# Five modulation chunks moved from the attention stage to the feed-forward stage of a two-block transformer kernel

### What does this kernel compute?

```python
def first_block(x, mem, ...):
    for l in range(DEPTH):
        y = hybrid_mixer(x, positions, w_in[l], ...)      # 24 heads, 6 chunks of gates
        x = layer_norm(alpha * x + y, ln_mix_g[l], ln_mix_b[l])
        y = memory_cross_attention(x, mem, xa_w_q[l], xa_w_kv[l], xa_w_o[l])
        x = layer_norm(alpha * x + y, ln_xa_g[l], ln_xa_b[l])
        y = swiglu_ffn(x, ffn_w_gu[l], ffn_w_down[l])
        x = layer_norm(alpha * x + y, ln_ffn_g[l], ln_ffn_b[l])

def second_block(x, c, ctx, c_ctx, ada_w, ada_b, ...):
    for l in range(DEPTH):
        mod_lat = (silu(c) @ ada_w[l] + ada_b[l])[:, None, :]
        mod_ctx = silu(c_ctx) @ ada_w[l] + ada_b[l]
        sh1, sc1, g1, sh2, sc2, g2 = jnp.split(mod_lat, 6, axis=-1)
        ...
```

### What does the change do?

In each layer of the first block, the five modulation chunks (0 to 4) leave the attention stage. There the six gate chunks follow each other, and the 24 heads are laid over 48 units, all dense, instead of 68: the first eight heads keep one unit before their transposes and two before their values, the other sixteen have one or none before the transposes and one before the values. In the feed-forward stage, each of the five rounds of two gate-up chunks gets one modulation chunk of four units, between the first pair of down units and the second gate-up chunk; its column products come after the second unit of that gate-up chunk. The modulation chunk takes a half of `lin` in turn with the gate-up chunks. The number of units and the arithmetic stay as they were. Left out of the diff: arguments handed through, ScalarE's loop over the gate chunks, and renamed buffer indices.

```diff
@@ -56,18 +56,23 @@
 DIFF_BEFORE_V = [1, 2, 1, 1] * (STEPS // 4)
 
 
-BEFORE_T = [1] * 20 + [0] * 4
-BEFORE_V = [2] * HEADS
+BEFORE_T = [1] * NH + [1, 0] * NH
+BEFORE_V = [2] * NH + [1] * (2 * NH)
 XA_BEFORE_T, XA_BEFORE_V = [1, 1, 1, 1], [2, 2, 2, 0]
 
 
-LATE = (0, (0, 0), (1, 0), 1, (2, 0), (0, 1), 2, (1, 1), (2, 1), 3, 4)
+GATE_CHUNKS = ((0, 0), (1, 0), (2, 0), (0, 1), (1, 1), (2, 1))
+ADA_FFN = (0, 1, 2, 3, 4)
 ADA_XA, ADA_LN_XA, ADA_LN_FFN = (5, 6, 7), (8, 9), (10, 11)
 
 
-def ffn_units(chunk, unit, gu, down):
+def ffn_units(chunk, unit, gu, down, ada=None):
     def gate_up(j):
         chunk(gu, j * CH)
+
+    def modulation(i):
+        if ada is not None:
+            chunk(ada, ADA_FFN[i] * CH)
 
     def down_pair(j):
         for k in (2 * j, 2 * j + 1):
@@ -77,6 +82,7 @@
     for i in range(NCH // 2):
         gate_up(2 * i + 1)
         down_pair(2 * i)
+        modulation(i)
         gate_up(2 * i + 2)
         down_pair(2 * i + 1)
     for half in range(2):
@@ -124,11 +130,8 @@
             unit(ukv[part], ((0, 0), (1, 0)), CH)
         for j in (1, 2):
             chunk(w_in, C_COL + j * CH)
-        for c in LATE:
-            if isinstance(c, tuple):
-                chunk(w_in, GATE_COL + c[0] * D + c[1] * CH)
-            else:
-                chunk(ada, c * CH)
+        for br, d in GATE_CHUNKS:
+            chunk(w_in, GATE_COL + br * D + d * CH)
         for d in range(2):
             for n in range(3):
                 chunk(v["w_branch"][l, n], d * CH, kn=4)
...
@@ -570,7 +573,22 @@
                                    start=True, stop=True)
                 mm.then_inc(inverse_wide, 1)
 
-            def ffn(after=(), context_norm=False):
+            def ffn(after=(), context_norm=False, modulated=False):
+                side, middle = 0, None
+
+                def hidden():
+                    nonlocal side, middle
+                    side = 1 - side
+                    feature_chunk(side, after={1: middle} if middle else ())
+                    middle = None
+
+                def modulation():
+                    nonlocal side, middle
+                    if modulated:
+                        side = 1 - side
+                        run(modulation_units(side))
+                        middle = lambda p=side: modulation_columns(p)
+
                 def down(hp):
                     pe.wait_ge(hid_lo, t.next(hid_lo))
                     for k in range(2):
@@ -588,9 +606,10 @@
                     pe.matmul(aux[:, b, :].rearrange("p (n t) -> p n t", n=8),
                               zero_w[:, 0:1].to_broadcast([P, P]), zero_w[:, :].unsqueeze(1).to_broadcast([P, 8, 64]), start=True, stop=False, skip_group_check=True)
                 for _ in range(NCH // 2):
-                    feature_chunk(1)
+                    hidden()
                     down(0)
-                    feature_chunk(0)
+                    modulation()
+                    hidden()
                     down(1)
                 pe.wait_ge(hid_lo, t.next(hid_lo))
                 for h in range(2):
@@ -720,15 +739,8 @@
                 yield from feature_units(0)
                 yield from token_units(1, after={1: forget_queries})
                 forget_keys(0)
-                middle = lambda: forget_keys(1)
-                for i, c in enumerate(LATE):
-                    p = (i + 1) % 2
-                    if isinstance(c, tuple):
-                        yield from feature_units(p, after={1: middle} if middle else ())
-                        middle = None
-                    else:
-                        yield from modulation_units(p, middle)
-                        middle = lambda p=p: modulation_columns(p)
+                for i in range(len(GATE_CHUNKS)):
+                    yield from feature_units((i + 1) % 2, after={1: lambda: forget_keys(1)} if i == 0 else ())
 
             def memory_scores(h):
                 if h == 0:
@@ -778,12 +790,11 @@
                     transposes(g)
                     advance(fill, BEFORE_V[g])
                     values(g)
-                modulation_columns(1)
                 for d in range(2):
                     for br in range(3):
                         if d == 0:
                             pe.wait_ge(y_lo_done, t.next(y_lo_done, 4))
-                        feature_chunk((3 * d + br) % 2, 4, base=4 * br, src=(br_hi, br_lo))
+                        feature_chunk((3 * d + br + 1) % 2, 4, base=4 * br, src=(br_hi, br_lo))
                 mixer_out()
                 pe.wait_ge(inputs_ready, t.next(inputs_ready))
                 keys = feature_units(0, src=(br_hi, br_lo))
...
@@ -1251,7 +1258,18 @@
                     quarter_hi(3, x[:, quarter(3)])
 
             def ffn(conv, context_norm=False):
-                def hidden(p, units):
+                side = 1
+
+                def modulation():
+                    nonlocal side
+                    if not conv:
+                        side = 1 - side
+                        run(modulation_units(side))
+
+                def hidden(b, units):
+                    nonlocal side
+                    side = 1 - side
+                    p = side
                     hi_parts(units)
                     if conv:
                         act.wait_ge(conv_out, t.next(conv_out))
...
@@ -1675,18 +1695,13 @@
                 yield
                 yield from units(2)
                 forget_tiles(0)
-                middle = lambda: forget_tiles(1)
-                for i, c in enumerate(LATE):
+                for i in range(len(GATE_CHUNKS)):
                     yield from units(1)
                     lo_part()
-                    if middle:
-                        middle()
+                    if i == 0:
+                        forget_tiles(1)
                     yield
                     yield from units(2)
-                    p = (i + 1) % 2
-                    middle = None
-                    if not isinstance(c, tuple):
-                        middle = lambda c=c, p=p: modulation_bias(l, c, p)
 
             def first_layer(l):
                 copy(gb[:, :], par1("b_gate", l, 0, 24)).then_inc(gate_bias, 1)
...
@@ -1817,7 +1831,22 @@
                 settle().then_inc(x_ready, 1)
 
             def ffn(l, conv, context_norm=False):
-                def hidden(p, count, j):
+                side, bias = 1, None
+
+                def modulation(i):
+                    nonlocal side, bias
+                    if not conv:
+                        side = 1 - side
+                        lo_parts(4)
+                        bias = lambda p=side: modulation_bias(l, ADA_FFN[i], p)
+
+                def hidden(b, count, j):
+                    nonlocal side, bias
+                    side = 1 - side
+                    p = side
+                    if bias:
+                        bias()
+                    bias = None
                     if conv:
                         chunk_done(count)
                         w = [par2("ffn_conv", l, 16 * j + 4 * c, 4) for c in range(4)]
...
```

More of the change, by code:

```diff
@@ L144, in stream @@
             chunk(ada, c * CH)
-        ffn_units(chunk, unit, paired["ffn_w_gu"][l], v["ffn_w_down"][l])
+        ffn_units(chunk, unit, paired["ffn_w_gu"][l], v["ffn_w_down"][l], ada)
         for c in ADA_LN_FFN:
@@ L825, in first_layer @@
                     after[2] = lambda: spread_inverse(0)
-                ffn(after, l == L - 1)
+                ffn(after, l == L - 1, True)
                 norm_with_modulation()
@@ L1155, in first_fill @@
                 act.wait_ge(gate_bias, t.next(gate_bias))
-                for i, c in enumerate(LATE):
-                    p = (i + 1) % 2
[L1158 to L1161, removed]
+                for i, (br, d) in enumerate(GATE_CHUNKS):
+                    yield from gate_units((i + 1) % 2, br, d)
             def first_layer(l):
@@ L1262, in hidden @@
                     base = GB if conv else 0
-                    act.activation(zt(base + 8 + 2 * p, 2), src, ACT.Silu).then_inc(glu_ready, 1)
+                    act.activation(zt(base + 8 + 2 * b, 2), src, ACT.Silu).then_inc(glu_ready, 1)
                     act.wait_ge(hid_f32, t.next(hid_f32))
-                    act.activation(br_hi[:, p * CH:(p + 1) * CH], zt(base + 12 + 2 * p, 2), ACT.Copy).then_inc(hid_hi, 1)
+                    act.activation(br_hi[:, b * CH:(b + 1) * CH], zt(base + 12 + 2 * b, 2), ACT.Copy).then_inc(hid_hi, 1)
                 hidden(0, 4)
@@ L1269, in ffn @@
                     hidden(1, 4)
-                    hidden(0, 6)
+                    hi_parts(2)
+                    modulation()
+                    hidden(0, 4)
                     if context_norm and i == NCH // 2 - 1:
@@ L1708, in first_layer @@
                         output_lo(g // 2)
-                modulation_bias(l, LATE[-1], 1)
                 dve.wait_ge(gate_ready, t.next(gate_ready, 6))
@@ L1713, in first_layer @@
                     for br in range(3):
```

(12 more changed lines are left out.)

### What does the profiler show before the change?

The page is one execution under the profiler, slowest core; times in us unless marked ns, Lnnn a source line. Parts: engine busy times, 40 slices in busy tenths (PEclk is TensorE's granted clock), DMA queues, the critical chain, the costliest instruction groups (busy, mean ns, idle before and its releaser), DMA issues.

```text
span 3041.5 us, 51872 instructions
## 1 busy us (share of the span) xinstructions
PE 2924.7 (96%) x21822; PEld 2695.1 (89%) x21822; DVE 1080.1 (36%) x1976; ACT 1516.7 (50%) x1999; POOL 2177.2 (72%) x912
## 2 busy tenths in 40 slices
PE   7998989999999999999999999999999999899998
PEld 7887969989878879989899999878899989789998
DVE  2412412023214232221563433426624343464433
ACT  4666464455665454453564444445544444465443
POOL 6667687886667678886576886665576866557686
PEclk9999999999999989999999999999999999999999
DMA  6445455554445455554344554543354554334454
GB/s 219 140 152 179 148 191 176 182 196 164 152 151 183 164 176 180 186 196 148 132 152 153 179 177 151 189 133 118 126 173 146 187 175 154 124 125 160 152 177 150
DMA packets 136521, 495.39 MB, mean 163 GB/s; under 512 B 15072, under 2 KB 17760, under 8 KB 135136
## 3 DMA queue, kind: packets, MB, share of 16 engines
q1 hardware_dynamic: 131904, 480.53, 47.3%
q10 hardware_dynamic: 4384, 11.54, 1.1%
HBM read 488.86 MB, written 3.15 MB: 162 GB/s over the span
## 4 chain that ended last, share of the span: by engine, by line
PE 83%; ACT 5%; DVE 5%; DVEq 2%; POOL 2%; issue 1%; ACTq 1%; DMA 1%; SPq 0%
PE lin L469 18%; PE lin L470 17%; PE lin L471 17%; PE aux L469 4%; PE aux L471 4%; PE aux L470 4%; PE lin L495 2%; PE lin L496 2%; PE lin L497 2%; PE aux L562 2%; ACT whi L1017 2%; POOL wlo L448 2%; PE aux L909 1%; PE aux L633 1%; PE aux L925 1%
## 5 line engine op out<-in xcount | busy, mean ns | idle before, releaser
L448 POOL TENSOR_TENSOR wlo<-raw,whi 128x1024 fp32r<-128x1024 f32 x908 | 2177.0, 2414 | 850.0 <-ACT whi L1017 849.3
L1017 ACT ACTIVATE whi<-raw 128x1024 fp32r<-128x1024 f32 x908 | 949.7, 1057 | 990.3 <-PE lin L471 731.9
L469 PE MATMUL lin<-in_hi,whi 128*128 128x256 f32 x3968 | 1148.7, 289 | 24.7 <-POOL wlo L448 22.0
L470 PE MATMUL lin<-in_lo,whi 128*128 128x256 f32 x3968 | 1130.2, 285 | 0.0
L471 PE MATMUL lin<-in_hi,wlo 128*128 128x256 f32 x3968 | 1129.6, 285 | 0.0
L469 PEld LDWEIGHTS lin<-in_hi,whi 128*128 128x128 f32 x3968 | 769.2, 194 | 62.6 <-issue 52.7
L470 PEld LDWEIGHTS lin<-in_lo,whi 128*128 128x128 f32 x3968 | 769.6, 194 | 0.6
L471 PEld LDWEIGHTS lin<-in_hi,wlo 128*128 128x128 f32 x3968 | 768.7, 194 | 0.0
L469 PE MATMUL aux<-br_hi,whi 128*128 128x256 f32 x880 | 250.0, 284 | 7.6 <-DVE br_lo L1458 7.6
L471 PE MATMUL aux<-br_hi,wlo 128*128 128x256 f32 x880 | 249.8, 284 | 0.0
L470 PE MATMUL aux<-br_lo,whi 128*128 128x256 f32 x880 | 249.7, 284 | 0.0
(11 more groups left out here) (247 smaller groups left out, 3663.4 us busy)
## 6 DMA issues: line engine op xcount, KB each, us to landing
raw<-in_wstream SPq DMA_DIRECT2D x908, 512.0 KB, 3.3
Z<-in_rel ACTq DMA_DIRECT2D x2, 1536.0 KB, 7.3
Z<-in_mem_t ACTq DMA_DIRECT2D x2, 1024.0 KB, 7.4
kv_store<-Z ACTq DMA_DIRECT2D x2, 1024.0 KB, 6.9
Z<-kv_store ACTq DMA_DIRECT2D x2, 1024.0 KB, 10.8
x<-in_x_t SPq DMA_DIRECT2D x1, 1024.0 KB, 4.8
Z<-in_ctx_t SPq DMA_DIRECT2D x1, 1024.0 KB, 4.8
out_x<-x SPq DMA_DIRECT2D x1, 1024.0 KB, 3.8
```

What stands on the lines that cost most here:

```text
L448: pool.tensor_tensor(wlo[s][:, :], raw[s][:, :], whi[s][:, :].bitcast(F32), ALU.subtract).then_inc(lo_pool, 1)
L469: pe.matmul(out, wh, xh, start=start, stop=False, skip_group_check=True)
L470: pe.matmul(out, wh, xl, start=False, stop=False, skip_group_check=True)
L1017: act.activation(whi[s][:, :], raw[s][:, :], ACT.Copy).then_inc(hi_ready, 1)
```

### What were the times without the change?

| | before |
|---|---|
| median of three runs | 3052.51 us (3045.93 to 3053.8) |
| profiled execution | 3043.33 us, span 3041.5 us |
| TensorE matmuls | 2924.7 us busy, 96% |
| TensorE weight loads | 2695.1 us busy, 89% |
| GpSimd (low parts) | 2177.2 us busy, 72% |
| ScalarE | 1516.7 us busy, 50% |
| VectorE | 1080.1 us busy, 36% |
| granted clock of TensorE, mean | 0.972 of full speed |
| chain that ended last | PE 83%, ACT 5%, DVE 5%, POOL 2% |

### Did it help?

New time over old: 1.0055, so slower.

The changed kernel takes 3065.99 us as the median of nine runs (3051.68 to 3073.07), the kernel before 3049.76 us on the same chip. The ratio is 1.0055 (95% interval 1.0041 to 1.0069), which is about 16.8 us.

The account below looks back on a forecast made before the run. TensorE was taken to set the feed-forward pace, 2.84 us a unit against GpSimd's 2.36. Per layer, 11 us of new waiting less 8 us gained in attention gave +3, +6 in all: 3058 us, range 3032 to 3082.

Parts of the forecast that it names:

- The sign: Whole kernel: a net loss of 3 us per layer, 6 us in all, with a chance of 0.40 for slower.
- The main cause: Feed-forward stage: TensorE uses four light units in 3.7 us, but GpSimd needs 9.4 us for them.
- The work goes over without gain: Both stages: five modulation chunks, 23 us of TensorE per layer, leave the attention stage and return in the feed-forward stage.
- The gain in the attention stage: Attention stage: about half of the probability waits and clock loss goes with dense cover, 8 us per layer gained.
- One premise: Attention stage: a head now has 1.5 units of cover instead of three.
- The waits in the feed-forward stage: Feed-forward stage: with four slots, 2.2 us of waiting per modulation chunk, 11 us per layer.
- the dense units refill the slots before the next burst: Feed-forward stage: dense units behind a modulation chunk refill the four slots before the next chunk.
- The step that was short: Feed-forward stage: waiting of 11 us per layer was the whole extra price, with nothing for a lower clock.
- The other side: Slots absorb most of the burst, attention loses nearly all waits and clock drops: 5 to 10 us per layer gained; faster 0.36.

### Why the prediction held in its main lines, and where a term was short

The forecast was 3058 us, a loss of 6 us, with a chance of 0.40 for a loss; the kernel takes 3065.99 us, a loss of 16.8 us by the ratio. The sign and its cause came out as forecast, the size did not: the loss is nearly three times as large. The sign was also less sure than the sum looks, since +3 us per layer is the difference of two estimates, 11 and 8 us, and an error of 3 us in one of them would have taken it away.

**The main cause.** The moved modulation units are light for TensorE (0.92 us each) but as heavy for GpSimd as any (2.4 us each), and what lies ready in the four slots does not bridge a burst of four: three light units pass, and the fourth waits. In the feed-forward stage GpSimd has little to spare (2.4 of 2.84 us per dense unit). TensorE waits for GpSimd for 11.2 us per layer there, and not at all before. With GpSimd writing an eighth of the columns for these units (0.46 us instead of 2.40) and everything else in place, the ratio to the kernel before falls from 1.0055 to 1.0000; with the units spread one to three dense ones and the same arithmetic, it is 0.9979, and no wait for GpSimd is recorded in the stage.

**The work goes over without gain.** It was said that 23 us of modulation matmuls per layer leave one stage and come back in the other, 46.6 us in all. With the five chunks left out of both stages the kernel takes 2986.49 us where the kernel before takes 3046.3, 60 us less, and by the ratios 76 us less than the changed kernel; the 46.6 us fit inside both numbers. This agrees with the step; the share of the matmuls in the two numbers was not measured alone.

**The gain in the attention stage.** Beyond the moved work 8 us per layer were forecast, from fewer waits and fewer clock drops. The 60 us (53 to 67) leave (60 - 46.6) / 2 = 6.7 us, 3 to 10 us by the interval, so the sum fits. Its parts fit less well. Half of the waits for the copied probabilities was to go, and a quarter went: 8.3 of 10.9 us per layer are left. One premise was too low as well: a head was said to have 1.5 units of cover, which holds for sixteen heads, while all 24 have 48 units, 2 each. For the clock a single stretch says little: from 180 to 200 us it rose from 0.83 to 1.00, but from 240 to 260 us it fell from 1.00 to 0.83. Over all heads of the first layer it was 0.96 before and 0.97 after, and 0.96 again in the kernel without the five chunks, whose attention stage is the same. So how much of the gain is clock and how much cover is not shown.

**The waits in the feed-forward stage.** 2.2 us per chunk and 11 us per layer were forecast from GpSimd's 9.4 us for four units, ScalarE's 1.06 us and four slots. The trace has 0.90 + 1.33 us in the burst at 508 us, and 11.2 us per layer. That the dense units refill the slots before the next burst held too: no burst waits longer than the first. The Trainium skill, in GPSIMD Engine Reference, section 3.1 (Elementwise), gives 4497 ns for an fp32 `tensor_tensor` add of 2048 elements on this engine; half of that, 2.25 us, is an estimate for 1024 elements. The trace's 2.40 us for a subtraction of 128x1024 numbers is close to it.

**The step that was short.** These waits were taken for the whole extra price of the stage, and a lower clock was put at nothing there. By the runs the stage took 76 us, 30 us more than the matmuls that came in, so 15 us per layer and not 11, with 4 us of uncertainty either way by the intervals (the profiled executions with and without the chunks give 18). The trace shows what goes with the waits: behind five of the ten bursts the granted clock fell, behind the first to 0.58 over 4 us. At an estimated 1.7 us each these are 4.3 us per layer. With the bursts left in place and GpSimd's work cut, and with the units spread, the clock was 1.00 over the same rounds in the profiled executions. With 15 in the place of 11, and 6.7 in that of 8, the sum is +8.3 us per layer, 16.6 in all; that this meets the measured loss proves nothing, since both numbers are worked out from the same measured times.

**The other side.** It was named as 5 to 10 us gained per layer if the slots absorb most of the burst. They do not: three units pass and the fourth waits. With the units spread evenly a small gain of 0.21% (0.07 to 0.34) appears, 3040.48 us against 3046.3 us.

**A picture that had to be mended.** After the result it was thought that about 2.8 units lie ready as a burst begins, so that two light units in a row would be free. With two before and two behind the pair of down units the kernel took 3057.46 us, and 8.3 us of waits per layer were left; with single units at one to one with dense ones it took 3047.42 us with 5.9 us left. How many light units adjoin is not all that counts, but how many fall within the time in which GpSimd can catch up: a dense unit returns 2.84 - 2.4 = 0.4 us, a light one costs 2.4 - 0.9 = 1.5 us, so as an estimate each light unit wants three to four dense ones beside it. At one to three no wait for GpSimd was left.

### What carries over to other kernels?

When work is moved beside a stage that looks saturated on one engine, list what each moved piece costs on every engine of its pipeline: a piece that is light on the pacing engine may carry full weight for the one that feeds it. Spread such pieces in the ratio at which the feeder recovers, rather than in one burst or in pairs; here one in four turned a loss of 0.55% into a gain of 0.21%. And price both stages before moving, waits and clock: here the attention stage gave 13 us beyond the moved work in all, and the feed-forward stage took 30.

### What was not expected?

The runs of the changed kernel scatter with the granted clock of the whole execution: 3051.68 us at 0.977 and 3073.07 us at 0.969. The other kernels scatter too: with GpSimd's work on the light units cut, 3036.11 us at 0.978 and 3053.71 us at 0.972. So a profiled execution shows places better than sizes.

All ten bursts of the changed kernel hold TensorE up by the same 0.9 and 1.3 us, yet the clock falls behind five of them only: in the first layer behind the first, third and fourth, in the second layer behind the last two. Why these five is not shown.

With the units spread one to three, TensorE waits 3.6 us per layer for ScalarE's copy of the modulation row. Whether a later place for the column products would give that back was not tried.

With GpSimd's work on the light units cut, a wait of 1.0 us per burst stays, since one slot's refill (ScalarE's copy and a full low part) takes longer than three light units on TensorE. More slots were not tried.
